# Separate buffers and order lines for the last block's merge, and gate products ahead of branch products

## What was changed

Block 3 gets a merge buffer (`MG3`) and a residual buffer (`X13`) of its own, in space of the indexer's that is free by then; two of the nine weight slots of block 3 are given up for it. The merge products of block 3, its weight loads, its loads of x and its residual adds become lines of their own in the planner, so they may come ahead of steps of block 2; its merge products wait for the end of block 2's `h`. In every block the order of a chunk's products is m1, m0, m3, m2 in place of m0, m1, m2, m3.

```diff
--- before.py
+++ after.py
@@ -36,9 +36,10 @@
 RING = {"D": 2, "PR": 4, "PT": 2, "RR": 2, "CU": 1, "TB": 4, "XB": 2, "PP": 2, "GG": 4, "YG": 2}
 RING_A = {"T": 2, "Q": 2, "K": 2, "U": 2, "X": 4, "XB": 3, "SQ": 2, "QH": 2, "KK": 2, "QT": 2, "QI": 4}
 W_SMALL = [0, 1, 2, 3]
-W_LAST = [4, 5, 6, 0, 1, 2, 3, 7, 8]
+W_LAST = [4, 5, 6, 0, 1, 2, 3]
+X_LAST = (10, 11, 12)
 SLOT_FREE = {0: [("stm", 7)], 1: [("stm", 7)], 2: [("ym", 15)], 3: [("yo", 15)]}
-SCORES_IN_SLOT = {4: (10, 11), 5: (11, 12), 6: (12, 13), 7: (14, 15), 8: (15,)}
+SCORES_IN_SLOT = {4: (12, 13), 5: (14, 15), 6: (15,)}
 SLOT_FREE.update({sl: [("dm", qt) if qt < 14 else ("eq", NP - 1, qt % 2) for qt in tiles] for sl, tiles in SCORES_IN_SLOT.items()})
 CONV_MG = [("ps", 0, 8), ("g1", 0, 4), ("pa", 0, 8), ("g2", 0, 4), ("g1", 4, 8), ("g2", 4, 8)]
 CONVS = [("mg",) + c for c in CONV_MG] + [("wo", nh) for nh in range(2)]
@@ -86,7 +87,7 @@
 
 def last_use(ld):
     if ld[0] == "mg":
-        return ("m3", ld[1], ld[2])
+        return ("m2", ld[1], ld[2])
     if ld[0] == "wo":
         return ("op", ld[1], 3, ld[2])
     if ld[0] == "gu":
@@ -426,29 +427,30 @@
         slot_last[sl] = ld
         if ld[1] == 0:
             af += [("cv", CONVS.index(c)) for c in conv_of(ld) if CONVS.index(c) >= N_CONV_A]
-        add("SP", "w", ld, 5.0 if ld[0] == "mg" else 6.3, af, prio=3)
+        add("SP", "w3" if ld[1] == 3 else "w", ld, 5.0 if ld[0] == "mg" else 6.3, af, prio=3)
 
     for b in range(NBLK):
         tail = b == NBLK - 1
+        post = "post3" if tail else "post"
         add("SP", "xn", ("ldxn", b), 6.0, [("u", b - 1, 21)] if b else [("ym", 15)], prio=1)
         if b:
             add("SP", "ys", ("ldys", b), 3.0, [("m0", b - 1, 7)], prio=1)
         for t in range(4):
-            add("SP", "x", ("ldx", b, t), 3.0, [("sty", b - 1, 1, t)] if b else [("spy", 3)], prio=2)
+            add("SP", "x3" if b == 3 else "x", ("ldx", b, t), 3.0, [("dm", qt) for qt in X_LAST] if b == 3 else [("sty", b - 1, 1, t)] if b else [("spy", 3)], prio=2)
         for oc in range(8):
             w = ("mg", b, oc)
-            add("PE", "post", ("m0", b, oc), 4 * MM, [w, ("ldys", b) if b else ("yo", 3)], prio=3, ring="PR", freer=("mp", b, oc, 0))
-            add("PE", "post", ("m1", b, oc), 8 * MM, [("ldxn", b)], prio=3, ring="PR", freer=("mt", b, oc, 0))
-            add("PE", "post", ("m2", b, oc), 4 * MM, [("ya", 4 * b + 3)], prio=3, ring="PR", freer=("mp", b, oc, 1))
-            add("PE", "post", ("m3", b, oc), 8 * MM, [], prio=3, ring="PR", freer=("mt", b, oc, 1))
+            add("PE", post, ("m1", b, oc), 8 * MM, [w, ("ldxn", b)] + ([("h", b - 1, 21)] if tail else []), prio=3, ring="PR", freer=("mt", b, oc, 0))
+            add("PE", post, ("m0", b, oc), 4 * MM, [("ldys", b) if b else ("yo", 3)], prio=3, ring="PR", freer=("mp", b, oc, 0))
+            add("PE", post, ("m3", b, oc), 8 * MM, [], prio=3, ring="PR", freer=("mt", b, oc, 1))
+            add("PE", post, ("m2", b, oc), 4 * MM, [("ya", 4 * b + 3)], prio=3, ring="PR", freer=("mp", b, oc, 1))
             for z in range(2):
                 add("ACT", "post", ("mt", b, oc, z), 0.62, [("m1" if z == 0 else "m3", b, oc)], prio=1.5, ring="TB", freer=("ma", b, oc))
                 add("DVE", "mp", ("mp", b, oc, z), 0.69, [("mt", b, oc, z), ("m0" if z == 0 else "m2", b, oc)], prio=1.5)
-            add("POOL", "ma", ("ma", b, oc), 1.3, [("mp", b, oc, 1)] + ([("dn", b - 1, 1, 3, 2)] if b else []), prio=1.5)
+            add("POOL", "ma", ("ma", b, oc), 1.3, [("mp", b, oc, 1)] + ([("ad", 15, 1536, 1)] if b == 3 else [("dn", b - 1, 1, 3, 2)] if b else []), prio=1.5)
         for nh in range(2):
             for t in range(4):
-                add("PE", "post", ("op", b, t, nh), 8 * MM, [("wo", b, nh), ("ma", b, 7)], prio=3, ring="PR", freer=("rs", b, t, nh))
-                add("DVE", "rs", ("rs", b, t, nh), 0.69, [("op", b, t, nh), ("ldx", b, t)], prio=1.5)
+                add("PE", post, ("op", b, t, nh), 8 * MM, [("wo", b, nh), ("ma", b, 7)], prio=3, ring="PR", freer=("rs", b, t, nh))
+                add("DVE", "rs3" if tail else "rs", ("rs", b, t, nh), 0.69, [("op", b, t, nh), ("ldx", b, t)], prio=1.5)
                 if nh == 1:
                     add("ACT", "sq", ("sq", b, t), 1.24, [("rs", b, t, 1)], prio=1.5)
         add("ACT", "sq", ("sr", b), 3.0, [("sq", b, 3)], prio=1.5)
@@ -621,6 +623,8 @@
     wsg = RD_.take([128, NT, 4], F32)
     KV1 = RD_.cur
     SB = Region(arena, KV1, ARENA_BYTES)
+    SX = Region(arena, KV1, KV1 + 8192)
+    MG3 = SX.take([128, 8, 512], BF16)
     RR = [SB.take([128, 2, 512], F32) for _ in range(2)]
     PT = [SB.take([128, 1024], BF16) for _ in range(2)]
     OH = SB.take([128, 8, 64], BF16)
@@ -640,6 +644,9 @@
     R_ODD = Region(arena, R_EVEN.end, R_EVEN.end + 25600)
     SPARE = R_ODD.end
     assert SPARE + 8192 + 4096 + 64 <= ARENA_BYTES, SPARE
+    SX = Region(arena, R_ODD.start, R_ODD.start + 16384)
+    X13 = SX.take([128, 4, D], F32)
+    MGS, X1S = [MG, MG, MG, MG3], [X1, X1, X1, X13]
     isc, SGN, TIE = {}, {}, {}
     for pi, ph in enumerate(PHASES):
         ri = R_ODD if pi % 2 else R_EVEN
@@ -652,7 +659,7 @@
 
     def at_byte(off):
         return Region(arena, off, off + 8192).take([128, 4096], BF16)
-    WS = small + [at_byte(SPARE)] + [at_byte(R_ODD.start + 8192 * i) for i in range(3)] + [at_byte(R_EVEN.start + 8192 * i) for i in range(2)]
+    WS = small + [at_byte(SPARE)] + [at_byte(R_ODD.start + 16384)] + [at_byte(R_EVEN.start + 8192 * i) for i in range(2)]
 
     S5_ = Region(arena, F0, F0 + 92160)
     WT = S5_.take([128, 2, 2, 16, 128], BF16)
@@ -1343,7 +1350,8 @@
         ys_in = sig("m_ys_in")
         x_in = [sig("m_x_in%d" % t) for t in range(4)]
         y_st = [sig("m_y_st%d" % t) for t in range(4)]
-        w_in_s = [sig("m_w_in%d" % i) for i in range(9)]
+        x_in3 = [sig("m_x_in3_%d" % t) for t in range(4)]
+        w_in_s = [sig("m_w_in%d" % i) for i in range(7)]
         ix_mm = sig("m_ix_mm")
         s_mm = sig("m_s_mm")
         pv = sig("m_pv")
@@ -1565,7 +1573,7 @@
                     i.then_inc(gl_mm.sem, gl_mm.up(n))
                 elif kind in ("m0", "m1", "m2", "m3"):
                     _, b, oc = st
-                    w = weights(("mg", b, oc)) if kind == "m0" else w_slot(("mg", b, oc))
+                    w = weights(("mg", b, oc)) if kind == "m1" else w_slot(("mg", b, oc))
                     if oc == 0 and kind == "m0":
                         if b:
                             e.wait_ge(ys_in.sem, 16 * b)
@@ -1589,7 +1597,7 @@
                         e.wait_ge(mgd.sem, mgd.at((b, 7)))
                     bank_free(st)
                     for kc in range(8):
-                        i = e.matmul(bank(st), lhsT=MG[:, kc, tsl(t)], rhs=w[:, kc, :], start=(kc == 0), stop=(kc == 7))
+                        i = e.matmul(bank(st), lhsT=MGS[b][:, kc, tsl(t)], rhs=w[:, kc, :], start=(kc == 0), stop=(kc == 7))
                     i.then_inc(bk.sem, bk.up(st))
                 elif kind == "xt":
                     _, b, t = st
@@ -1728,7 +1736,7 @@
                     _, b, t = st
                     e.wait_ge(x1_ok.sem, x1_ok.at((b, t, 1)))
                     jk = dump_free()
-                    e.activation(out=jk[:, 0:D], in_=X1[:, t, :], func=AF.Square, accum_out=ss2[:, 4 * b + t:4 * b + t + 1]).then_inc(sqs.sem, sqs.up((b, t)))
+                    e.activation(out=jk[:, 0:D], in_=X1S[b][:, t, :], func=AF.Square, accum_out=ss2[:, 4 * b + t:4 * b + t + 1]).then_inc(sqs.sem, sqs.up((b, t)))
                     dumps.append((sqs, (b, t)))
                 elif kind == "sr":
                     b = st[1]
@@ -1947,8 +1955,11 @@
                 elif kind == "rs":
                     _, b, t, nh = st
                     e.wait_ge(bk.sem, bk.at(("op", b, t, nh)))
-                    e.wait_ge(x_in[t].sem, 16 * (b + 1))
-                    e.scalar_tensor_tensor(out=X1[:, t, csl(nh)], in0=bank(("op", b, t, nh)), scalar=0.5, in1=X1[:, t, csl(nh)], op0=ALU.mult, op1=ALU.add).then_inc(x1_ok.sem, x1_ok.up((b, t, nh)))
+                    if b == NBLK - 1:
+                        e.wait_ge(x_in3[t].sem, 16)
+                    else:
+                        e.wait_ge(x_in[t].sem, 16 * (b + 1))
+                    e.scalar_tensor_tensor(out=X1S[b][:, t, csl(nh)], in0=bank(("op", b, t, nh)), scalar=0.5, in1=X1S[b][:, t, csl(nh)], op0=ALU.mult, op1=ALU.add).then_inc(x1_ok.sem, x1_ok.up((b, t, nh)))
                 elif kind == "rc":
                     b = st[1]
                     e.wait_ge(sqs.sem, sqs.at(("rt", b)))
@@ -1961,7 +1972,7 @@
                     prev = ring_prev("XB", st)
                     if prev is not None:
                         e.wait_ge(bk.sem, bk.at(("xt",) + prev[1:]))
-                    e.scalar_tensor_tensor(out=XN[P.ring_idx[st] % 2], in0=X1[:, t, :], scalar=rs2[:, 4 * b + t:4 * b + t + 1], in1=g2b, op0=ALU.mult, op1=ALU.mult).then_inc(xn_ok.sem, xn_ok.up((b, t)))
```

(18 more changed lines are left out.)

## The program it belongs to

```python
h = _rms(x, norm1_g)
u, q, k, v, qi, ki, wi, gates = split(h @ w_in)
y_ssm = _s5_branch(u, ...)                       # state-space branch
y_att = _dsa_branch(q, k, v, qi, ki, wi)         # top-256 keys per query by an indexer, then attention
g_ssm, g_att = split(gates, 2)                   # each [tokens, 1024]
merged = sigmoid(g_ssm) * (y_ssm @ w_proj_ssm) + sigmoid(g_att) * (y_att @ w_proj_attn)
x = x + merged @ w_out
h2 = _rms(x, norm2_g)
x = x + (silu(h2 @ w_ffn_gate) * (h2 @ w_ffn_up)) @ w_ffn_down
```

## Baseline

| | |
|---|---|
| median of 3 runs | 1389.28 us (1388.01 to 1392.5) |
| profiled execution, its time | 1390.05 us |
| profiled execution, span of the slowest core | 1388.5 us |
| TensorE matmuls busy | 1096.8 us, 79% |
| VectorE / ScalarE / GpSimd busy | 906.5 / 816.1 / 390.3 us |
| chain that ended last | PE 53%, issue 14%, DVE 9%, ACT 8%, POOL 8%, DMA 5% |
| chain by line | L1612 (gate and up) 20%, L1626 (down) 10%, L1581 (merge) 7% |

### Profiler output for the unedited kernel

One profiled execution on the slowest core, in us unless ns is written; L12 is line 12 of the kernel. 1 busy time (PEld: TensorE's weight loads), 2 busy tenths in 40 slices (PEclk: granted clock), 3 DMA queues, 4 the chain that ended last, 5 costly groups with the idle time before them and its releaser, 6 DMA issues.

```text
span 1388.5 us, 24281 instructions; the slowest of 8 cores (1374.3 to 1388.5 us)
## 1 busy us (share of the span) xinstructions
PE 1096.8 (79%) x6632; PEld 517.3 (37%) x6632; DVE 906.5 (65%) x1423; ACT 816.1 (59%) x1372; POOL 390.3 (28%) x1140
## 2 busy tenths in 40 slices
PE   0798834278458668898878799988879899997999
PEld 0345412134213233343333444443434344433444
DVE  5898837855467787888886788879678831123211
ACT  4654543357577677678768967886988434313110
POOL 0101003542466643435454223344311000110000
PEclk9999976557759879999899999999979999998999
DMA  5968551647668666334444143346413334852411
GB/s 154 238 139 112 78 99 50 114 71 130 112 101 210 169 165 149 100 128 142 136 140 141 66 162 103 133 138 220 151 65 126 114 130 174 271 177 91 145 54 61
DMA packets 56243, 182.58 MB, mean 131 GB/s; under 512 B 10080, under 2 KB 25312, under 8 KB 45536
## 3 DMA queue, kind: packets, MB, share of 16 engines
q1 hardware_dynamic: 45744, 151.15, 32.9%
q0 software_dynamic: 8736, 29.24, 16.1%
q10 hardware_dynamic: 1632, 0.65, 0.2%
HBM read 188.49 MB, written 42.99 MB: 167 GB/s over the span
## 4 chain that ended last, share of the span: by engine, by line
PE 53%; issue 14%; DVE 9%; ACT 8%; POOL 8%; DMA 5%; SPq 2%; POOLq 1%; ACTq 0%; DVEq 0%
PE psall L1612 20%; PE psall L1626 10%; PE psall L1581 7%; ACT arena L1664 2%; DMA arena<-arena 2%; PE psall L1485 2%; POOL arena L2055 2%; PE psall L1489 2%; PE psall L1503 2%; SPq L1324 2%; POOL arena L2056 2%; PE psall L1592 2%; POOL arena L2057 2%; DVE arena L1885 1%; PE psall L889 1%
## 5 line engine op out<-in xcount | busy, mean ns | idle before, releaser
L1885 DVE TENSOR_SCALAR_CACHE_REDUCE arena<-arena 128x1408 uint8<-128x1408 f32 (+6 forms) x224 | 313.9, 1408 | 100.3 <-POOL arena L2057 90.0
L1664 ACT ACTIVATE arena<-arena 128x1280 uint8<-128x1280 f32 (+6 forms) x224 | 304.0, 1357 | 109.9 <-POOL arena L2057 99.8
L1612 PE MATMUL psall<-arena 128*128 128x512 bf16 x1408 | 328.9, 390 | 6.1 <-ACT arena L1740 6.1
L1581 PE MATMUL psall<-arena 128*128 128x512 bf16 x768 | 187.5, 399 | 28.9 <-DVE arena L1946 25.5
L1612 PEld LDWEIGHTS psall<-arena 128*128 128x128 bf16 x1408 | 138.4, 100 | 176.3 <-issue 26.3
L1626 PE MATMUL psall<-arena 128*128 128x512 bf16 x704 | 162.2, 383 | 1.8 <-DVE arena L1978 1.8
L2055 POOL TENSOR_SCALAR arena<-arena 128x2 int32<-128x2 f32 x210 | 68.7, 327 | 288.6 <-ACT arena L1664 149.0
L1581 PEld LDWEIGHTS psall<-arena 128*128 128x128 bf16 x768 | 75.3, 102 | 129.3 <-issue 55.3
L1978 DVE TENSOR_TENSOR arena<-arena,psall 128x512 bf16<-128x512 f32 x88 | 60.4, 686 | 78.6 <-PE psall L1612 65.5
L1681 ACT ACTIVATE arena<-psall 128x512 bf16<-128x512 f32 x136 | 80.7, 594 | 52.6 <-PE psall L1489 51.5
L1677 ACT ACTIVATE arena<-psall 128x512 bf16<-128x512 f32 x136 | 81.0, 595 | 35.4 <-PE psall L1485 31.3
(11 more groups left out here) (248 smaller groups left out, 1659.3 us busy)
## 6 DMA issues: line engine op xcount, KB each, us to landing
arena<-wgu_scratch SPq DMA_DIRECT2D x44, 1024.0 KB, 4.8
arena<-wm_scratch SPq DMA_DIRECT2D x32, 768.0 KB, 7.5
arena<-x SPq DMA_DIRECT2D x32, 512.0 KB, 7.0
arena<-wd_scratch SPq DMA_DIRECT2D x16, 1024.0 KB, 4.9
arena<-wo_scratch SPq DMA_DIRECT2D x8, 1024.0 KB, 5.6
y<-arena SPq DMA_DIRECT2D x32, 256.0 KB, 2.3
arena<-wd_scratch SPq DMA_DIRECT2D x8, 768.0 KB, 4.2
wgu_scratch<-w_ffn_gate POOLq DMA_DIRECT2D x5, 1024.0 KB, 14.0
```

Of the source, the lines that this page charges most:

```text
L1581: i = e.matmul(bank(st), lhsT=w[:, o0 + 128 * kc:o0 + 128 * kc + 128], rhs=src[:, kc, :], start=(kc == 0), stop=(kc == n - 1))
L1612: i = e.matmul(bank(st), lhsT=w[:, kc, :], rhs=XB[:, kc, :], start=(kc == 0), stop=(kc == 7))
L1664: e.activation(out=jk[:, 0:width(qt)], in_=isc[qt], func=AF.Sign, bias=bias, accum_out=CNT[:, k, 1:2]).then_inc(ca.sem, ca.up((k, j)))
L1885: e.tensor_scalar(out=jk[:, 0:width(qt)], in0=isc[qt], scalar1=thr, scalar2=float(KSEL - width(PAIR[k][1])), op0=ALU.is_ge, op1=ALU.add, a ...
```

## Timing with the edit

Change in run time: -1.3%.

The changed kernel takes 1374.32 us (median, 1370.95 lowest) beside 1390.55 us for the kernel before in the same runs: ratio 0.9874, 95% interval 0.9846 to 0.9902, so 1.0 to 1.5% faster. The forecast was 1383 us. One of the seven runs of the changed kernel was a slow one (1475.13 us, granted clock of TensorE 0.80 to 0.81 on four cores), and the ratio leaves it out.

The account below looks back on a forecast made before the run. TensorE was taken to bound the kernel after the last threshold search, sharing the path with VectorE, ScalarE and GpSimd before it. Savings of 2.5 + 0.6 + 3, about 6 us, gave 1383 us, between 1368 and 1396.

Parts of the forecast that it names:

- The buffers free less than it looks: Ahead of the last attention tile only three products of block 3's chunk 0 can run; the fourth merge load waits for block 2's last down product.
- The idle time at the attention's end, 2.5 us: Around the last attention tile, the second gate product and postponed down products fill 2.5 us of TensorE's 3.2 us idle.
- The bubbles of merge, norm and first transposes stay: Behind the attention, bubbles of 3.3 and 7.9 us remain, since block 2 must be finished by then.
- Seven weight slots in place of nine: In block 3, the two weight slots given up were taken to cost nothing.
- Gate product first, 0.6 us at the end of the last merge: At the last merge's end, the gate product's sigmoid (0.61 us) runs beneath the branch product, saving 0.6 us.
- Fewer waits for banks in blocks 0 to 2, 3 us at the end: TensorE's 25.5 us of waits for the bank-freeing multiply lose 10 us, of which 3 us reach the end as smaller backlog.
- The way to the other side, a later search: The new interleaving ends the last search some 8 us later, giving about 1397 us; chance of slower 0.21.

## Looking back

### Why the prediction had the direction and a third of the size

**The main cause.** What stands behind the last threshold search, the tail, is 11.1 us shorter (288.5 us became 277.4, medians over the cores of the profiled executions), by another order of the same work on TensorE. The search itself ends about where it did (over all runs compared, at 1090.8 us before and 1089.5 after on the middle core). On core 3 the tail shrank by 10.9 us. Of this, 4.15 us are TensorE's idle time up to block 3's merge (6.09 us became 1.94), 3.5 us are gate and up products of block 2 that are done by the time the search ends (16 matmuls fewer behind it), 1.4 us are half clock at the start of block 3's merge that no longer comes (the unbroken row of merge matmuls took 225 ns each, 40.44 us for 180, and takes 217, 37.28 us for 172), and 0.75 us are a sigmoid behind the last merge product. These make 9.8 us; the rest, about 1.1 us, I can't assign. The measured time fell by 16 us (ratio 0.9874, 13.6 to 21.4 us of 1390.55). What goes beyond the 11 us of the tail lies ahead of the search's end, where cores and runs scatter over more than 10 us, and isn't settled. A part of it may be cores with a lower granted clock: in another group of runs of the kernel before, 9 of 22 had cores with a mean granted clock of 0.885 or less, with a median span of 1391.0 us against 1379.3 us for the others, and the changed kernel had none in 6 runs.

**"The buffers free less than it looks": right.** The prediction held that of block 3 only three products of the first chunk can run ahead of the last attention tile, and that its fourth merge load waits for block 2's last down product. On core 3 that load was issued at 1187.2 us, behind the last down product (its end was at 1187.1), and three products of the first chunk ran ahead of the attention's end (20 matmuls, 12 before). With the new order of work kept and the merge and residual of block 3 put back into the shared buffers, with the x loads behind the last store, the tail was 277.4 us again. So in the tail the memory was not the gain; the freedom that it gave to the planner was. In the kernel before, no down product lay behind the last product with V; planned with buffers and lines alone, down products did, and the tail fell to 277.8 to 279.6 us.

**The idle time at the attention's end, 2.5 us: mis-sized.** This is the step that failed by most. I looked at one window of 8 us and took 2.5 of its 3.2 us of idle time. The change gave back 4.15 us of idle time over the whole stretch from the search to the merge, since waits for the exponentials and for the division inside the attention were covered too, and 1.4 us of clock: on core 0 before, the granted clock behind that idle time was 0.59 and then 0.50 (at 0.50 the lower level of 1.2 GHz) for some 3.5 us, and on core 3 after, where TensorE had idled for only 0.95 us, it was 1.00. The sum had no term for the clock. By the Trainium skill, page "TensorE: Matmul & The Clock Gate", section "What's actually happening", the half rate is the default and activity releases it; the traces agree, with 0.50 behind the pause and 0.95 a little later in the same row of products. In the old buffers and the old plan, putting off three down products of the last tile (and moving two merge products a little ahead and one add back) took 3.1 us off the tail.

**"The bubbles of merge, norm and first transposes stay": right.** From the output products to the end it took 147.7 to 148.1 us over the cores before and 148.0 to 148.1 us after (146.0 us on one core). Seven weight slots in place of nine, for which the prediction took no cost, show none there either: the 172 matmuls of the merge ran without a break.

**Gate product first, 0.6 us at the end of the last merge: right in size.** The sigmoid left the chain and the multiply follows the last product at once, 0.75 us less.

**Fewer waits for banks in blocks 0 to 2, 3 us at the end: near in size, too simple as a reason.** The prediction took 10 us off TensorE's waits for the multiply that frees its banks, and 3 us of this as a smaller backlog behind the search. These waits fell from 25.5 to 11.2 us on core 0, and the backlog by 3.5 us. But other waits grew: all waits of TensorE from 380 to 1083 us fell only from 115.9 to 113.8 us there, and by 1.3 and 4.9 us on cores 3 and 6. And the order of products doesn't bring the gain by itself. With the four products swapped in place in the old plan, the waits for the multiply fell to 8.6 us, yet the search ended 5 us later on the middle core and no time was won. With the new plan kept and the products swapped back in place (blocks 1 to 3, all chunks but the first), the search ended 10.8 us later. ScalarE waited 33.6 us there for the products under its sigmoids where it had waited 12.5, and all its waits grew by 9.3 us on core 0. ScalarE takes its instructions in the planned order, so a late product holds up the counting passes of the search behind the sigmoid; that this is what moved the search is argued from these waits. The Trainium skill says of the order, page "PSUM — Partial Sum Buffer", section "Engine vs sequencer instructions", that the queues of ScalarE and VectorE are strict FIFO, and the trace agrees by those 33.6 us. Planned anew with the products' order alone, 48 matmuls left the backlog and the tail was 278.1 us, but the search ended 2.3 us later, and the kernel was 0.5% faster (0.2 to 0.9%). In each of its runs compared the slowest core was one with a lower granted clock (0.885 or less).

**The way to the other side, a later search: real, but not here.** The prediction's rival was a last search that ends some 8 us later. Both edits that changed the order of the merge's products in place, without planning the other engines' steps with it, brought a later search, by 5 and 10.8 us. The whole change, planned as one, did not.

**After the result I first held that the order of the products was worth little** in the tail without the buffers. That fell: planned anew with that order alone, the tail was 278.1 us where I expected 288 or more. Each half alone brings nearly the whole tail, by another route. What stays open: why the search ended 5 us later when the products were swapped in place in the old plan (ScalarE's wait for the products under its sigmoids fell there, to 0.8 to 1.4 us), and the 4 us between the medians of the changed kernel and of the one with its plan in the old buffers, whose tails have the same median, 277.4 us.

### What to carry to other kernels

Where a planner orders several engines, a change of buffers or of one engine's order is first of all a new plan: price the stretch behind the last fixed point (here the end of the search) by what is left there and by its idle time, and count the clock behind each pause with it. Fillers that need nothing are best kept for the end of a latency-bound stretch. And an order that is changed in place on one engine should be planned anew for those that wait in a fixed order as well: both times that it wasn't done here, the search ended later, by 5 and 10.8 us.

### What the runs showed of the hardware

- A pause of 4.5 us in which TensorE was busy for 1.28 us was followed by a granted clock of 0.59, then 0.50, for 3.5 us in all. On core 3 of the changed kernel single pauses of about 0.95 us behind long rows of products left it at 1.00.
- The part of the span behind the last search agrees within 2.0 us over the eight cores of every kernel here, and within 0.3 us in three of the eight, while the end of the search differs by 13 to 27 us between the cores of one execution.
- Some of that comes from cores whose granted clock is lower in one stretch, in pairs. In the profiled execution with the products' order alone, cores 4 and 5 had 0.84 in the first 200 us (the others 0.93 to 0.95), and cores 2 and 3 had 0.80 between 380 and 700 us (the others 0.85 to 0.88). These four took 1379.2 to 1389.6 us, the others 1362.7 to 1375.0.
- The first 200 us are a part that no edit touched. With the products swapped in place, two cores of the same execution had the following (columns: window, its length, busy us of PE, PEld, DVE, ACT, POOL with counts, granted clock, DMA share, GB/s), first core 1:

```profile
0.00:200.00 200.00, 132.72 (x1065) 73.06 (x1066) 150.57 (x301) 111.51 (x261) 13.80 (x25) 0.93 0.69 144
```

and then core 7:

```profile
0.00:200.00 200.00, 135.91 (x1008) 73.35 (x1009) 144.10 (x277) 100.79 (x235) 13.30 (x24) 0.83 0.70 137
```

Core 1 ended its search at 1095.1 us, core 7 at 1112.6 us.
